# Expert gate and value weights loaded by pairs of steps, with transposes and hi/lo splits of two steps joined

### What does this kernel compute?

```python
def swiglu(h, w_gate_up, w_down):
    gu = h @ w_gate_up                      # 1024 x 5632
    g, u = jnp.split(gu, 2, axis=-1)
    return (jax.nn.silu(g) * u) @ w_down    # 2816 x 1024

def moe_swiglu(h, w_router, b_router, w_gate_up, w_down):
    logits = (t @ w_router) + b_router
    top_v, top_i = lax.top_k(logits, TOP_K)
    gates = ...                             # softmax over the two, 0 elsewhere
    for e in range(N_EXPERTS):              # 8
        y = y + gates[:, e:e + 1] * swiglu(t, w_gate_up[e], w_down[e])
```

### What does the change do?

Gate and value columns of two steps are now loaded together: a G unit holds two k-tiles of 512 gate and 512 value columns (rows of 2 KB instead of 1 KB), and four G units serve two steps. They are followed by two D units of the pair of steps before; the eleventh step keeps its A and B. A G unit is still 12 matmuls of 512 columns, six into each of two banks, whose moving operand and output are now two runs of 256 columns. The silu and the product of both steps of a pair come together, two units after the last G. The four transposes of a pair stand together in one bank, and one operation each makes hi and lo of both steps. The second scatter uses bank 2 instead of bank 6 and follows the first at unit 3; both scatter-adds stand at unit 6 (before at 3 and 5); the gather moves from unit 24 to 27 and the operations on the gathered values from 27 to 30. CAP is 128, the value that was used before, so shapes of an expert's tokens are unchanged, and the loop over further rounds stays the one extra round that it was. `fin2` is a buffer for a scratch output at the end. The matmuls, the splits and the bytes are the same in number.

```diff
 FFN_ORDER = sorted([(ffn_unit(k, s), k, s) for k in "ABD" for s in range(STEPS)])
+def moe_order():
+    out = []
+    for p in range(STEPS // 2):
+        out += [("G", p, q) for q in range(4)]
+        if p:
+            out += [("D", 2 * p - 2, 0), ("D", 2 * p - 1, 0)]
+    return out + [("A", STEPS - 1, 0), ("B", STEPS - 1, 0)] + [("D", s, 0) for s in range(STEPS - 3, STEPS)]
+MOE_ORDER = list(enumerate(moe_order()))
+MOE_UNIT = {key: u for u, key in MOE_ORDER}
+def in_last(s):
+    return MOE_UNIT["B", s, 0] if s == STEPS - 1 else MOE_UNIT["G", s // 2, 3]
+def act_after(s):
+    return in_last(s) + 2
+def hi_after(s):
+    return MOE_UNIT["D", s - s % 2, 0] - 1 if s < STEPS - 3 else MOE_UNIT["D", STEPS - 3, 0]
 FFN_ADA = {("A", 1): 20, ("B", 1): 21, ("A", 2): 22, **{("B", s): 21 + s for s in range(2, STEPS)}}
...
+        def transposed(steps):
+            return bank[2][:, 0:2 * steps * CAP].rearrange("p (k n) -> p k n", n=CAP)
+        def slots_of(a, steps):
+            return a[:].rearrange("p s k n -> p (s k) n")[:, 0:2 * steps, 0:CAP]
...
-            def expert_load(e, u, kind, s):
+            def expert_load(e, u, kind, s, q):
                 gu = t["moe_w_gate_up"][0][bass.ds(e, 1)].rearrange("a k n -> (a k) n")
                 dn = t["moe_w_down"][0][bass.ds(e, 1)].rearrange("a k n -> (a k) n")
                 k = SLOT_ORDER[u % MOE_RING]
-                ffn_load(raw[k], gu, dn, kind, s, raw_full[k])
-
-
-            for u, kind, s in FFN_ORDER[:MOE_RING]:
+                if kind == "G":
+                    src = gu.rearrange("(p k) (g n) -> p (k g) n", p=P, g=2)
+                    sp.dma_start(raw[k][:].rearrange("p (k n) -> p k n", k=4),
+                                 src[:, 4 * q:4 * q + 4, 512 * s:512 * s + 512]).then_inc(raw_full[k], 16)
+                else:
...
             def ffn_silu(s, units, a0, tile, chunks, done):
-                act.wait_ge(units_pe, units + (ffn_unit("B", s) + 1))
+                act.wait_ge(units_pe, units + ((ffn_unit("B", s) if chunks == NCH else in_last(s)) + 1))
                 if s >= 2:
                     act.wait_ge(t_done, a0 + (s - 1))
+                rows = P if chunks == NCH else CAP
                 for c in range(chunks):
                     b = c if chunks == 2 else s % 2
-                    nc.scalar.activation(tile[:, s % 2, c, :], bank[b][:, 0:256], ACT.Silu).then_inc(silu_done, 1)
+                    nc.scalar.activation(tile[0:rows, s % 2, c, :], bank[b][0:rows, 0:256], ACT.Silu) \
+                        .then_inc(silu_done, 1)
...
+            def moe_hi(s, steps, units, t0):
+                act.wait_ge(t_done, t0 + (s + steps))
+                act.wait_ge(units_pe, units + (MOE_UNIT["D", s + steps - 3, 0] + 1 if s >= 2 else 0))
+                nc.scalar.activation(slots_of(a_hi, steps), transposed(steps), copy).then_inc(at_hi, steps)
...
             def expert(units, experts, steps, one, turn, last):
-                for u, kind, s in FFN_ORDER:
+                for u, (kind, s, q) in MOE_ORDER:
                     if u >= 3:
                         moe_split(u, units, experts)
+                    for s2 in range(0, STEPS - 1, 2):
+                        if u == hi_after(s2):
+                            moe_hi(s2, 2, units + W_MOE, steps + T_DENSE)
                     if u == 7:
                         act.wait_ge(pick_tr, one + 1)
-                        nc.scalar.activation(pick_t[:, :, :], bank[3][:, 0:SEQ].rearrange("p (c n) -> p c n", c=NCH),
+                        nc.scalar.activation(pick_t[0:CAP, :, :],
+                                             bank[3][0:CAP, 0:SEQ].rearrange("p (c n) -> p c n", c=NCH),
                                              copy).then_inc(pick_t_ready, 1)
                     for s2 in range(STEPS):
-                        if u == ffn_unit("B", s2) + 2:
+                        if u == act_after(s2):
                             ffn_silu(s2, units + W_MOE, steps + T_DENSE, mact, 1, None)
-                            if s2 >= 1:
-                                ffn_hi(s2 - 1, units + W_MOE, steps + T_DENSE, (s2 - 1) % 2, 1)
-                    if u == ffn_unit("B", STEPS - 1) + 2:
+                    if u == act_after(STEPS - 1):
                         gathered_hi(turn + 2)
-                ffn_hi(STEPS - 1, units + W_MOE, steps + T_DENSE, (STEPS - 1) % 2, 1)
+                moe_hi(STEPS - 1, 1, units + W_MOE, steps + T_DENSE)
...
+            def moe_lo(s, steps, t0):
+                dve.wait_ge(at_hi, t0 + (s + steps))
+                V.tensor_tensor(slots_of(a_lo, steps), transposed(steps), slots_of(a_hi, steps).bitcast(f32),
+                                ALU.subtract).then_inc(at_ready, steps)
...
             def expert(e, units, steps, one, turn, final):
-                for u, kind, s in FFN_ORDER:
+                for u, (kind, s, q) in MOE_ORDER:
                     if u >= 3:
                         moe_split(u, units)
-                    if u in (3, 5):
-                        c = (u - 3) // 2
-                        scatter_add(turn * NCH + (c + 1), c, e, 6)
+                    for s2 in range(0, STEPS - 1, 2):
+                        if u == hi_after(s2):
+                            moe_lo(s2, 2, steps + T_DENSE)
                     if u == 21:
                         dve.wait_ge(pick_tr, one + 1)
                         pick_tokens(e + 1)
-                    if u == 27:
+                    if u == 30:
                         dve.wait_ge(g_ready, turn * 2 + 2)
                         gathered_values(turn + 2)
                     for s2 in range(STEPS):
-                        if u == ffn_unit("B", s2) + 2:
+                        if u == act_after(s2):
                             ffn_act(s2, steps + NCH * STEPS, mact, 1)
-                            if s2 >= 1:
-                                ffn_lo(s2 - 1, steps + T_DENSE, (s2 - 1) % 2, 1)
-                    if u == ffn_unit("B", STEPS - 1) + 2:
+                    if u == 6:
+                        scatter_add(turn * NCH + 1, 0, e, 6)
+                        scatter_add(turn * NCH + 2, 1, e, 2)
+                    if u == act_after(STEPS - 1):
                         gathered_lo(turn + 2)
-                ffn_lo(STEPS - 1, steps + T_DENSE, (STEPS - 1) % 2, 1)
+                moe_lo(STEPS - 1, 1, steps + T_DENSE)
...
+            def pair_unit(w, q):
+                wh, wl = (a[w % SPLIT_RING][:].rearrange("p (k g n) -> p k g n", k=2, g=2) for a in (hi, lo))
+                for j in range(2):
+                    o = bank[j][0:CAP, :].rearrange("p (g n) -> p g n", g=2)
+                    for kk in range(2):
+                        kt = 2 * q + kk
+                        ah, al = h_hi[:, kt, 0:CAP], h_lo[:, kt, 0:CAP]
+                        cols = slice(256 * j, 256 * j + 256)
+                        mm(o, ah, wh[:, kk, :, cols], start=kt == 0, stop=False)
+                        mm(o, ah, wl[:, kk, :, cols], start=False, stop=False)
+                        last = mm(o, al, wh[:, kk, :, cols], start=False, stop=kt == KT - 1)
+                last.then_inc(units_pe, 1)
...
             def ffn_transposes(s, tile, chunks):
+                rows = P if chunks == NCH else CAP
                 for kk in range(2):
                     for c in range(chunks):
-                        n = P * (chunks * kk + c)
-                        last = tr(bank[2][:, n:n + P], tile[:, s % 2, c, P * kk:P * kk + P], ident)
+                        n = rows * (chunks * kk + c) + (2 * CAP * (s % 2) if chunks == 1 else 0)
+                        last = tr(bank[2][:, n:n + rows], tile[0:rows, s % 2, c, P * kk:P * kk + P],
+                                  ident[0:rows, 0:rows])
                 last.then_inc(t_done, 1)
...
             def expert(units, steps, one, turn):
-                for u, kind, s in FFN_ORDER:
+                acts, ats = steps + STEPS, steps + T_DENSE
+                for u, (kind, s, q) in MOE_ORDER:
                     w = W_MOE + u
-                    if u < 2:
-                        pe.wait_ge(g_ready, turn * 2 + (u + 1))
+                    if kind == "G" and q == 0:
+                        pe.wait_ge(act_ready, acts + 2 * s)
+                    if u in (0, 2):
+                        pe.wait_ge(g_ready, turn * 2 + (u // 2 + 1))
                     if kind == "A":
-                        pe.wait_ge(act_ready, steps + (STEPS + max(0, s - 1)))
+                        pe.wait_ge(act_ready, acts + (STEPS - 2))
                     if kind == "D":
-                        pe.wait_ge(at_ready, steps + (T_DENSE + s + 1))
-                        if s == STEPS - 2:
-                            pe.wait_ge(act_ready, steps + (STEPS + STEPS))
-                            ffn_transposes(s + 1, mact, 1)
+                        pe.wait_ge(at_ready, ats + (s + 1))
                     pe.wait_ge(units_dve, units + (N_DENSE + u + 1))
                     if kind == "D":
```

(136 more changed lines are left out.)

37 lines of the change are left out of this document (20 added, 17 removed).

### What did one profiled run look like?

How to read it: one execution, slowest core, us unless ns; L and a number is a source line. 1 busy time by engine, 2 the same in 40 slices (tenths; PEclk the granted TensorE clock), 3 DMA queues, 4 the chain that set the end, 5 groups by cost and what they waited for, 6 DMA issues and landing times.

```text
span 1570.6 us, 18760 instructions
## 1 busy us (share of the span) xinstructions
PE 1466.1 (93%) x6487; PEld 1202.7 (77%) x6487; DVE 1257.6 (80%) x1483; ACT 834.1 (53%) x752; POOL 97.3 (6%) x46
## 2 busy tenths in 40 slices
PE   4899978999979999978999999999999999999994
PEld 2787756888857777767888888888888888888883
DVE  5999666666779945876989989899898998998986
ACT  1442333333333325434767667677675776776753
POOL 0035020000023122000000000000000000000000
PEclk9899988999989999988999999999999999999997
DMA  9988646666536764754999989999999899999941
GB/s 333 358 299 268 200 146 214 221 231 218 205 118 223 265 216 165 268 175 148 358 313 350 368 297 350 318 342 372 297 353 362 302 357 310 345 368 300 352 158 42
DMA packets 287764, 427.37 MB, mean 272 GB/s; under 512 B 7984, under 2 KB 211768, under 8 KB 287712
## 3 DMA queue, kind: packets, MB, share of 16 engines
q1 hardware_dynamic: 286896, 424.03, 79.2%
q0 software_dynamic: 816, 2.69, 0.7%
HBM read 425.64 MB, written 1.05 MB: 272 GB/s over the span
## 4 chain that ended last, share of the span: by engine, by line
PE 84%; DVE 9%; issue 3%; ACT 3%; DMA 1%; SPq 0%; DVEq 0%; ACTq 0%
PE bank L1247 17%; PE bank L1249 17%; PE bank L1248 17%; PE bank L1265 7%; PE bank L1267 7%; PE bank L1266 7%; PE bank L1532 4%; DVE acc L759 2%; PE bank L1327 2%; PE bank L1426 1%; DVE x_sb L857 1%; ACT hi L403 1%; DVE lo L736 1%; DVE val_t L819 1%; DMA x_sb<-in_x 1%
## 5 line engine op out<-in xcount | busy, mean ns | idle before, releaser
L1125 DVE TENSOR_TENSOR lo<-raw,hi 128x2048 fp32r<-128x2048 f32 x261 | 594.8, 2291 | 85.4 <-ACT hi L403 78.1
L403 ACT ACTIVATE hi<-raw 128x2048 fp32r<-128x2048 f32 x261 | 500.5, 1921 | 169.4 <-PE bank L1249 137.8
L1247 PE MATMUL bank<-hi,h_hi 128*128 128x512 f32 x1200 | 485.4, 405 | 33.1 <-DVE h_lo L827 14.8
L1248 PE MATMUL bank<-lo,h_hi 128*128 128x512 f32 x1200 | 478.0, 398 | 0.0
L1249 PE MATMUL bank<-hi,h_lo 128*128 128x512 f32 x1200 | 477.8, 398 | 0.0
L1247 PEld LDWEIGHTS bank<-hi,h_hi 128*128 128x128 f32 x1200 | 232.3, 194 | 86.0 <-DVE h_lo L827 15.3
L397 ACT ACTIVATE hi<-raw 128x2048 fp32r<-128x2048 f32 x92 | 175.8, 1915 | 186.8 <-PE bank L1249 115.3
L1248 PEld LDWEIGHTS bank<-lo,h_hi 128*128 128x128 f32 x1200 | 232.6, 194 | 49.4 <-issue 1.7
L1249 PEld LDWEIGHTS bank<-hi,h_lo 128*128 128x128 f32 x1200 | 231.6, 193 | 49.9
L1265 PE MATMUL bank<-hi,a_hi 128*128 128x512 f32 x568 | 233.4, 411 | 5.1 <-DVE a_lo L953 3.1
L1267 PE MATMUL bank<-hi,a_lo 128*128 128x512 f32 x568 | 224.3, 395 | 0.0
(11 more groups left out here) (174 smaller groups left out, 821.0 us busy)
## 6 DMA issues: line engine op xcount, KB each, us to landing
raw<-in_moe_w_gate_up SPq DMA_DIRECT2D x176, 1024.0 KB, 6.8
raw<-in_moe_w_down SPq DMA_DIRECT2D x88, 1024.0 KB, 6.7
raw<-in_ada_w SPq DMA_DIRECT2D x48, 1024.0 KB, 5.2
raw<-in_ret_w_in SPq DMA_DIRECT2D x24, 1024.0 KB, 6.7
raw<-in_ffn_w_gate_up SPq DMA_DIRECT2D x22, 1024.0 KB, 5.4
raw<-in_sgu_w_in SPq DMA_DIRECT2D x16, 1024.0 KB, 12.7
raw<-in_ffn_w_down SPq DMA_DIRECT2D x11, 1024.0 KB, 4.9
raw<-in_sgu_w_out SPq DMA_DIRECT2D x8, 1024.0 KB, 4.9
```

The costliest lines, as they stand in the source:

```text
L403: nc.scalar.activation(hi[w % SPLIT_RING][:], raw[k][:], copy).then_inc(split_hi, 1)
L1125: V.tensor_tensor(lo[w % SPLIT_RING][:], raw[k][:], hi[w % SPLIT_RING][:].bitcast(f32), ALU.subtract).then_inc(units_dve, 1)
L1247: mm(bank[b][:], ah, wh[:, cols], start=kt == 0, stop=False)
L1248: mm(bank[b][:], ah, wl[:, cols], start=False, stop=False)
```

### What were the times without the change?

| what | value |
|---|---|
| median of 3 executions | 1567.15 us (1565.61 to 1570.23) |
| span of the profiled execution | 1570.6 us |
| TensorE busy | 1466.1 us, 93% |
| VectorE busy | 1257.6 us, 80% |
| ScalarE busy | 834.1 us, 53% |
| 16 DMA engines, main queue | 79.2% of the span, 272 GB/s over the span |
| packets | 287764, of which 211768 under 2 KB |
| chain that ended last, by engine | PE 84%; DVE 9%; issue 3%; ACT 3%; DMA 1% |

### Did it help?

Slower: a run takes 1.3% more time than it did.

| kernel | median us | runs | ratio to before, 95% interval |
|---|---|---|---|
| before | 1567.65 (1565.61 to 1570.23) | 4 | |
| changed | 1588.28 (1585.38 to 1590.85) | 4 | 1.0132 [1.0114, 1.0150] |

The account below looks back on a forecast made before the run. TensorE was taken to bound the expert stage. New waits 3.1 us, less old wait 0.4 and transposes 0.5, gave +2.2 per expert, 18 over eight, of which 14 were taken: 1581 us, range 1563 to 1591.

Parts of the forecast that it names:

- Nobody waits for the transfers: Loads of the expert stage: 2 KB rows help the transfers but save no time, since the split copies wait for TensorE.
- The product of step 10 is late: Expert's tail: VectorE's product ends near 9.9 us after the gather, D8 near 8.6, so TensorE waits 1.3 us.
- The wait before the last down unit: Expert's tail: a_lo ends near 14.0 us after the gather, D9 near 12.9, so 1.1 us; old wait 0.4.
- The next expert's start: Unit 4 waits for both products of the first pair, queued on VectorE behind the lo of unit 5: 0.5 us.
- The 0.2 us that the scatter-adds were to cost: Next expert's start: scatter-adds hold the shared bank for some 0.2 us.
- Joined transposes save 0.1 us a pair: TensorE: fixed costs saved, estimated at 0.1 us for each of five pairs per expert, 4 us over 8 experts.
- The discount: Of 18 us summed over eight experts only 14 were taken, because short queues may absorb some.
- the sum: Per expert: new waits 3.1, less old wait 0.4 and transposes saved 0.5, gives +2.2 us; 18 over eight.

### Why was the prediction right in direction, and where its terms missed?

**The main cause.** The change takes no work from TensorE, which bounds the expert part, and makes it wait for VectorE, which works its queue in one order: 2.51 us more per expert (105.35 against 102.84 us from one expert to the next), 20.1 us over eight, against 20.6 us between the medians. The larger part comes from one order at an expert's tail. At unit 30 VectorE first had to do the joined lo of steps 8 and 9. That lo needs transposes that TensorE makes only after the gather (7.4 us) and the next unit, so VectorE stood idle for 7.19 us, and only then came 2.63 us of gathered values, a 2.28 us split and the product of step 10, for which TensorE waited. With just these values put ahead of that lo the kernel took 1574.3 us instead of 1588.3. The distance from one expert to the next fell by 1.43 us, 11.4 us over eight, so this order is worth 11 to 14 us. Putting the gather and its values back three units, with the joined operations kept, gave the same, 1574.9 us. Moving both late in the kernel before, which has no joined lo, left it at 1567.0 us (ratio 0.9987). It takes the pair of them.

**Nobody waits for the transfers: held.** It was forecast that 2 KB rows would help the transfers and not the time. The main queue's packet time fell from 1244 to 1201 us for the same bytes, and no wait of ScalarE or TensorE in the expert part names a transfer, before or after.

**The product of step 10 is late: held.** Forecast 1.3 us of waiting before its transposes; the profile shows 1.12 us idle, 1.27 us from start to start (1.51 us from the last matmul of the down unit of step 8 to the transposes, where 0.24 is usual). The chain had been added up from the durations of the kernel before, and it came out in the order and nearly at the times forecast: the product was forecast to end 9.9 us after the gather and ended 10.0 us after it. The Trainium skill, page "DVE: scalar operands, raw-bit mode, write accounting and state across instructions", section 5, says that "The DVE's queue is one in-order queue". The trace agrees: of the 7.19 us for which VectorE stood idle in front of the lo, four of the eight gathered values could have run for all of it, and the other four once the gather was through. In the run that puts the values first, the first four start 4.35 us after the gather's start and the other four 7.70 us after it; counted so in the changed kernel, that is 1118.16 and 1121.51 us, while the idle time lasted from 1118.24 to 1125.43.

**The wait before the last down unit (D10, for its a_lo): over-sized.** It was put at 1.1 us in place of 0.39, so at 0.7 more. It added 0.21: from the last matmul of D9 to the first of D10 it is 0.99 us against 0.78. Part of the miss is a mixed measure. The 1.1 was the time by which a_lo ends after D9, and the 0.39 was idle time, which is shorter for the same wait. In the measure of the 1.1, by starts less the usual 0.23, the two are 0.76 and 0.55. The rest is size. Counted from the gather's end (the start of the unit behind it), a_lo ended at 13.7 us and not at 14.0, and D9 at 13.1 and not at 12.9.

**The next expert's start, where unit 4 waits for both products of the first pair behind the lo of unit 5: held, under-sized.** Forecast 0.5 us; measured 0.63 us idle, 0.79 us from start to start, and the first matmul after it takes 0.1 us longer to hand over. The 0.2 us that the scatter-adds were to cost, by holding the shared bank, did not show.

**Joined transposes save 0.1 us a pair: wrong.** The forecast gave this term as an estimate and named no row for it. From the last matmul before them to the first behind them, four joined ones take 0.59 us in the changed kernel,

```profile
1123.81 0.39 PE L1322 MATMUL bank<-hi,h_lo 128*128 128x512 f32 x1
1124.05 0.60 PE L1514 MATMUL bank<-cst,mact 128*128 128x128 f32 x4
1124.40 0.48 PE L1320 MATMUL bank<-hi,h_hi 128*128 128x512 f32 x1
```

and two take 0.37 us in the kernel before:

```profile
1116.57 0.39 PE L1249 MATMUL bank<-hi,h_lo 128*128 128x512 f32 x1
1116.81 0.38 PE L1426 MATMUL bank<-cst,mact 128*128 128x128 f32 x2
1116.94 0.48 PE L1265 MATMUL bank<-hi,a_hi 128*128 128x512 f32 x1
```

Over the usual 0.23 us and with 0.09 us for the slower first matmul, that is 0.45 us for the four and twice 0.23 us for two pairs. Nearly nothing is saved on TensorE, 0.05 us per expert. On VectorE the join does save, 0.686 us for one lo of 512 columns against twice 0.417. The Trainium skill, page "VectorE: DVE Perf Modes", section "The TRN2 errata — SBUF-src ops pay a fixed extra latency per instruction", gives (N+151)/0.96 ns for the fp32 tensor_tensor add, 691 ns for 512 columns and 2291 for 2048. The trace agrees for the subtracts of the splits, at 2290 ns, and nearly for the lo that reads PSUM, at 686.

**The discount: wrong, and the sum right in part by luck.** The waits were summed to 18 us, of which 14 were taken because queues might absorb some. All eight experts have the same three waits (in the six looked at, each to within 0.03 us). From start to start, the 2.51 us per expert are 1.33 at the transposes of step 10, 0.89 at unit 4, 0.21 at D10 and 0.13 at unit 2, less 0.05 at the joined transposes. The sum had 2.2. D10 was over-sized by 0.5 us and the scatter-adds by 0.2; unit 4 was under-sized by 0.4, the saving at the transposes did not come (0.45), and unit 2 was not foreseen (0.13). These misses largely cancel, which is why the sum without the discount was close (18 for 20.1).

**What remained.** With the tail mended 6 to 7 us were left between the medians (1574.3 and 1574.9 against 1567.9), 8.7 us by the distance between experts (1.08 us times eight). Most of it lies at an expert's start, in the wait for the first pair's products, and the rest in the longer wait before D10 and the late weight load. When the products of the first pair were moved ahead of a split, with the gather put back, the kernel took 1582.2 us, since VectorE then waited 1.68 us for the silu and the scatter-adds freed the transposes' bank 1.46 us late. With the scatter-adds cut in that kernel to 8 of 512 columns, which leaves out most of the experts' output, it took 1565.1 us, and the kernel before with the same cut 1567.0 us. So the units by pairs of steps are neutral by themselves, to within 2 us. An order that keeps all the work and removes what is left was not tried.

### What carries over to other kernels?

Joining two steps' small operations saved fixed costs here on VectorE, which did not bound the kernel, and made each of them wait for both steps. Ask of each joined operation what it waits for, and what stands behind it in its engine's order. Where an in-order engine waits, put ready work ahead of the wait: the same VectorE work in another order was worth 11 to 14 us here. And before an operation is moved to remove one wait, price the wait behind it: one edit removed a wait of 0.63 us and brought one of 1.46.

### What did the runs show that was not expected?

- Four transposes in a row take TensorE as long as two pairs apart, 0.45 against 0.46 us over the matmuls around them.
- A moving operand and an output of two runs of 256 columns cost a matmul nothing: starts are 0.227 us apart in G units, as in A and B units.
- Idle time understates a wait on TensorE. The last matmul shows 0.39 us while the next could have started after 0.23, and the first one after a wait takes 0.33 instead of 0.23 us to the next start. The three waits have 1.96 us more idle time than before, and 2.51 us per expert were lost, of which 0.13 us come from a late weight load that shows no idle time of the matmuls at all.
